# Input, first rows and result through SP's queue; the first weight chunk split ahead of the input's parts

## The diff under test

Both tiles of x, the gain row, the identity and the shift row are now loaded by SP, in this order, and SP's weight loads follow behind them in the same queue without a wait for x. The two rows come as two loads, so VectorE waits for the second one by itself, ahead of the last pass of the norm. ScalarE takes a square root of a constant before it waits for x. On ScalarE and on VectorE the first weight chunk is split ahead of the parts of x, the second chunk behind them as before. The result is stored by SP, behind all weight loads, and no longer by GpSimd.

```diff
--- before.py
+++ after.py
@@ -371,7 +371,10 @@
                 sp.dma_start(raw[:, c.raw, 0:c.width], stream[c.n, :, 0:c.width]).then_inc(landed[c.raw], 16)
 
             for t in range(T):
-                sp.wait_ge(sem(f"x_in{t}"), 16)
+                sp.dma_start(r[:, t, :], x_in[t * P:(t + 1) * P, :]).then_inc(sem(f"x_in{t}"), 16)
+            sp.dma_start(bc[:, 0, :], rows_in[0, :].partition_broadcast(P)).then_inc(sem("rows0"), 16)
+            sp.dma_start(ident, consts[:, CONST_AT["ident"][0]:CONST_AT["ident"][1]]).then_inc(sem("ident_in"), 16)
+            sp.dma_start(bc[:, 1, :], rows_in[1, :].partition_broadcast(P)).then_inc(sem("rows1"), 16)
             n = 0
             while n < NCHUNK:
                 if any(n == AT[f] for f in ("f0", "f1", "f2", "f3")):
@@ -384,6 +387,10 @@
                 else:
                     load(Chunk(n))
                     n += 1
+            for t in range(T):
+                sp.wait_ge(sem("final"), t + 1)
+                sp.dma_start(out[t * P:(t + 1) * P, :], r[:, t, :]).then_inc(sem("stored"), 16)
+            sp.wait_ge(sem("stored"), 16 * T)
 
 
         @block.gpsimd
@@ -391,17 +398,11 @@
             pool.memset(eps[:, 0:1], LN_EPS).then_inc(sem("eps_set"), 1)
             pool.memset(eps[:, 1:2], RMS_EPS).then_inc(sem("eps_set"), 1)
             pool.memset(half[:, :], -0.5).then_inc(sem("half_set"), 1)
-            for t in range(T):
-                pool.dma_start(r[:, t, :], x_in[t * P:(t + 1) * P, :]).then_inc(sem(f"x_in{t}"), 16)
-
             def rows(n, count, free, value):
-                if free:
-                    pool.wait_ge(*at(free[0], free[1], value))
+                pool.wait_ge(*at(free[0], free[1], value))
                 pool.dma_start(bc[:, 0:count, :], rows_in[n:n + count, :].partition_broadcast(P)).then_inc(
                     sem(f"rows{n}"), 16)
 
-            rows(0, 2, None, 0)
-            pool.dma_start(ident, consts[:, CONST_AT["ident"][0]:CONST_AT["ident"][1]]).then_inc(sem("ident_in"), 16)
             pool.dma_start(cols[:, :], cols_in).then_inc(sem("cols_in"), 16)
             pool.wait_ge(*at("emb", "x", 1))
             pool.dma_start(cst[:, 0:CONST_AT["ident"][0]], consts[:, 0:CONST_AT["ident"][0]]).then_inc(sem("const_in"), 16)
@@ -519,10 +520,6 @@
             inverse_root(at("ncross", "sq", 1), rstd[:, 0:T], ((0, T, ss[:, 0:T], float(X_D) / D),), X_D * RMS_EPS)
             rows(11, 1, ("xo", "tr"), 4)
             root_of_x("n2")
-            for t in range(T):
-                pool.wait_ge(sem("final"), t + 1)
-                pool.dma_start(out[t * P:(t + 1) * P, :], r[:, t, :]).then_inc(sem("stored"), 16)
-            pool.wait_ge(sem("stored"), 16 * T)
 
 
         @block.tensor
@@ -1555,9 +1552,11 @@
                 split_mix(4)
 
             act.wait_ge(sem("eps_set"), 2)
+            act.activation(sd[:, 3:4], eps[:, 0:1], ACT.Sqrt)
             ln_roots("emb", (sem("x_in1"), 16))
+            advance(0)
+            split_x("emb")
             advance(LEAD - 1)
-            split_x("emb")
             act.wait_ge(sem("cols_in"), 16)
             for l in range(DEPTH):
                 mixer(l)
@@ -1738,6 +1737,8 @@
                                                   op0=sign, op1=ALU.mult))
                     dve.wait_ge(*at(stage, "sd", t + 1))
                     link(dve.reciprocal(rstd[:, t:t + 1], sd[:, t:t + 1]))
+                    if stage == "emb":
+                        dve.wait_ge(sem("rows1"), 16)
                     dve.scalar_tensor_tensor(out=x[:, t, :], in0=r[:, t, :], scalar=rstd[:, t:t + 1], in1=bc[:, 1, :],
                                              op0=ALU.mult, op1=ALU.add).then_inc(sem("x"), 1)
                 if stage in BY_TILE:
```

## What the kernel has to compute

```python
def first_block(x, ln_emb_g, ln_emb_b, w_in, ...):
    x = layer_norm(x, ln_emb_g, ln_emb_b)
    for l in range(2):
        x = layer_norm(ALPHA * x + hybrid_mixer(x, w_in[l], ...), ln1_g[l], ln1_b[l])
        f = swiglu(x, ...) if l == 0 else moe_swiglu(x, ...)      # 8 experts, 2 for each row
        x = layer_norm(ALPHA * x + f, ln2_g[l], ln2_b[l])

def second_block(x, mem, positions, ...):                         # a second block of five parts
    x = x + 0.5 * swiglu(rmsnorm(x), ...)
    x = x + mixer(rmsnorm(x), positions)                          # gating and dilated attention
    x = x + memory_cross_attention(rmsnorm(x), rmsnorm(mem))
    x = x + 0.5 * swiglu(rmsnorm(x), ...)
    return rmsnorm(x, final_norm)
```

## The kernel as it stood

| what | before |
|---|---|
| median of three runs (lowest to highest) | 2126.33 us (2123.05 to 2126.62) |
| the profiled execution's own time, and its span | 2124.94 us, 2123.2 us |
| TensorE's matmuls busy | 2021.8 us, 95% of the span |
| VectorE busy, ScalarE busy | 1510.3 us (71%), 1238.6 us (58%) |
| the chain that ended last: TensorE, VectorE, ScalarE | 90%, 6%, 3% |
| the first product starts | 21.24 us |

### Profiler output for the unedited kernel

The page is one execution under the profiler, slowest core; times in us unless marked ns, Lnnn a source line. Parts: engine busy times, 40 slices in busy tenths (PEclk is TensorE's granted clock), DMA queues, the critical chain, the costliest instruction groups (busy, mean ns, idle before and its releaser), DMA issues.

```text
span 2123.2 us, 26423 instructions
## 1 busy us (share of the span) xinstructions
PE 2021.8 (95%) x9638; PEld 1684.8 (79%) x9638; DVE 1510.3 (71%) x1515; ACT 1238.6 (58%) x1288; POOL 98.0 (5%) x99
## 2 busy tenths in 40 slices
PE   6989998997999999999999999998999999989997
PEld 6877887876888888888888888876788798777886
DVE  5675455667899899989889998997555555545453
ACT  5444444544777777777777777765544444434433
POOL 1000000001000000000000000130200030000000
PEclk9999999997999999999999999999999999999999
DMA  7337554335999999999999999997555443434550
GB/s 315 112 128 279 184 184 143 129 120 183 370 382 383 375 383 380 385 369 384 372 385 375 384 381 366 392 378 284 190 197 179 148 158 125 156 127 160 197 178 20
DMA packets 78662, 548.72 MB, mean 258 GB/s; under 512 B 8992, under 2 KB 8992, under 8 KB 16896
## 3 DMA queue, kind: packets, MB, share of 16 engines
q1 hardware_dynamic: 72864, 519.77, 65.4%
q0 software_dynamic: 5712, 27.77, 3.5%
HBM read 540.68 MB, written 10.49 MB: 260 GB/s over the span
## 4 chain that ended last, share of the span: by engine, by line
PE 90%; DVE 6%; ACT 3%; issue 1%; DMA 0%; POOL 0%; DVEq 0%; ACTq 0%; POOLq 0%
PE ps L532 28%; PE ps L534 27%; PE ps L533 27%; DVE wlo L1682 2%; PE ps L735 1%; ACT whi L1272 1%; PE ps L667 1%; DVE resid L1741 0%; PE ps L1013 0%; PE ps L1034 0%; DVE r L1737 0%; ACT xth L1290 0%; PE ps L1041 0%; PE ps L548 0%; PE ps L1058 0%
## 5 line engine op out<-in xcount | busy, mean ns | idle before, releaser
L1682 DVE TENSOR_TENSOR wlo<-raw,whi 128x2048 fp32r<-128x2048 f32 (+4 forms) x506 | 1148.6, 2273 | 342.7 <-ACT whi L1272 338.1
L1272 ACT ACTIVATE whi<-raw 128x2048 fp32r<-128x2048 f32 (+4 forms) x506 | 950.2, 1880 | 209.3 <-PE ps L534 206.5
L532 PE MATMUL ps<-whi,xth 128*128 128x512 f32 (+3 forms) x1888 | 750.6, 398 | 23.0 <-DVE wlo L1682 6.5
L534 PE MATMUL ps<-whi,xtl 128*128 128x512 f32 (+3 forms) x1888 | 731.1, 387 | 0.0
L533 PE MATMUL ps<-wlo,xth 128*128 128x512 f32 (+3 forms) x1888 | 729.7, 386 | 0.0
L532 PEld LDWEIGHTS ps<-whi,xth 128*128 128x128 f32 x1888 | 359.7, 190 | 94.6 <-issue 16.5
L534 PEld LDWEIGHTS ps<-whi,xtl 128*128 128x128 f32 x1888 | 359.4, 190 | 70.2
L533 PEld LDWEIGHTS ps<-wlo,xth 128*128 128x128 f32 x1888 | 360.4, 191 | 62.8
L532 PE MATMUL ps<-whi,hth 128*128 128x512 f32 (+2 forms) x736 | 287.5, 391 | 6.6 <-DVE htl L1799 4.5
L534 PE MATMUL ps<-whi,htl 128*128 128x512 f32 (+2 forms) x736 | 286.1, 389 | 0.0
L533 PE MATMUL ps<-wlo,hth 128*128 128x512 f32 (+2 forms) x736 | 285.0, 387 | 0.0
(11 more groups left out here) (321 smaller groups left out, 1238.6 us busy)
## 6 DMA issues: line engine op xcount, KB each, us to landing
raw<-in_stream SPq DMA_DIRECT2D x475, 1024.0 KB, 7.0
raw<-in_stream SPq DMA_DIRECT2D x16, 768.0 KB, 4.4
bc<-in_rows POOLq DMA_DIRECT2D x5, 1024.0 KB, 5.1
slot_rows<-in_blank POOLq DMA_DIRECT2D x7, 512.0 KB, 8.8
kc<-slot_rows POOLq DMA_DIRECT2D x7, 512.0 KB, 9.0
sum_rows<-r POOLq DMA_DIRECT2D x7, 512.0 KB, 8.5
raw<-in_stream SPq DMA_DIRECT2D x4, 832.0 KB, 5.0
raw<-in_stream SPq DMA_DIRECT2D x4, 640.0 KB, 3.9
```

The source lines that it names most:

```text
L532: pe.matmul(o, ah, bh, start=start, stop=False, skip_group_check=True)
L534: return pe.matmul(o, al, bh, start=False, stop=stop, skip_group_check=True)
L1272: act.activation(whi[:, c.split, 0:c.width], raw[:, c.raw, 0:c.width], ACT.Copy).then_inc(hi_done, 1)
L1682: dve.tensor_tensor(wlo[:, c.split, 0:c.width], raw[:, c.raw, 0:c.width], f32(whi[:, c.split, 0:c.width]), ALU.subtract).then_inc(lo_done, 1)
```

## On the chip

Change in run time: -0.40%.

The changed kernel takes 2117.93 us (median of six runs, 2115.18 to 2120.3) where the kernel before took 2126.47 us beside it (six runs, 2123.05 to 2128.19): 8.5 us less, a ratio of 0.9960 with a 95% interval of 0.9949 to 0.9971. The profiled executions differ by 8.7 us in their spans.

The account below looks back on a forecast made before the run. Behind the start, TensorE carries 90% of the chain, so early gains should reach the end nearly whole; 1.3 + 1.6 + 3.2 + 0.6 = 6.7 us saved (0.32%), giving 2119.6 us, range 2115.5 to 2124.0.

Parts of the forecast that it names:

- x sooner: Start, x's load: SP issues at once, so x lands 0.9 to 1.8 us sooner, say 1.3.
- The norm: First layer norm: early root moves both table loads into the wait for x; VectorE alone needs 7.0 us, 1.6 saved.
- The order of the splits: Norm's end to first product: only one part of x is left to split, about 2.5 us instead of 5.75, 3.2 saved.
- The end: Last store: SP issues it in less than GpSimd's 0.53 us, after 0.81 us idle; worth about 0.6 us.
- Weights sharing with x and the rows: Start: weights share DMA engines with x and rows, norm starts several microseconds later, about 2131 us; slower given 0.05.
- The loss through the large constants: Before the third chunk: VectorE awaits large constants; some gain may be lost if they don't arrive earlier; no size given.

## Looking back

### Why the forecast of the time held, though two of its steps missed

The change saves 8.5 us (2126.47 to 2117.93), and the main cause, some 4.5 us of it, lies at the end of the program: with the store moved to SP, a drain of GpSimd no longer stands behind the last transfer. The next largest, 3.2 us, is the new order of the first splits. The forecast was 6.7 us less (2119.6 us, range 2115.5 to 2124.0). Its direction was right, and the measured time lies in its range, but two terms of its sum were mis-sized, the end too small by 3.95 us and the norm too large by 1.15.

- **x sooner: 1.3 us forecast, about 1.05 measured.** SP issues at 0.74 us what GpSimd issued from 1.37 on, and VectorE starts on x at 5.89 instead of 6.94. The forecast's bounds of 0.9 and 1.8 hold.

- **The norm: 1.6 us forecast, 0.45 measured. This step failed.** It counted from x's landing to the end of the norm's last pass, took the two table loads of ScalarE (1.28 us each) as what held the norm, and VectorE's own work, 7.0 us, as all that would be left once an early square root had moved them ahead of x. But the kernel before already showed another wait at the same place: VectorE's first pass idled 1.30 us for the gain row's DMA, and after the change, with a single table load left and that at 0.74 us, it idles 1.06 us for it. With the gain row replaced by ones written on the chip, the norm took 7.08 us behind x's landing, the forecast's figure; with the row loaded, it takes 8.1. With the early root alone taken out again, the norm's passes took 5.87 us instead of 5.51, so that the root is worth about 0.35 us as long as the row is late. The Trainium skill ("ScalarE activation tables: per-element evaluation and per-set limits", section "What a function is on this engine") puts a switch between two functions' sets at one table load of 1283 ns; the trace's 1.28 us agree, and the run without the early root shows how little of two such loads was on the path.

- **The order of the splits: 3.2 us forecast, 3.19 measured.** The forecast let VectorE split the first weight chunk while TensorE turns x, and then one part of x instead of four, and the trace shows just that: from the end of the norm to the first product it took 5.75 us and takes 2.56. With the parts of x ahead of the first chunk again, the first product started 3.99 us later and the span was 4.2 us longer, with a ratio of 0.9976 to the kernel before instead of 0.9960: within the scatter, the microseconds ahead of the first product are passed on whole through 9,600 matmuls. That run also shows that the order on ScalarE has a share: with the second chunk ahead of x's parts, ScalarE waits for that chunk's data until 14.10 us and turns to x only at 15.59.

- **The end: 0.6 us forecast, 4.55 measured. This step failed, too.** It looked at the store alone, which SP should issue in less time than GpSimd, and there it was right: from the last pass to the end of the wait for the data it took 3.32 us before and takes 2.69. (Of the 0.81 us for which GpSimd idled ahead of its last store, all but 0.30 was the pass itself, still running.) What it left out came behind: in the kernel before 4.2 us passed at the end with no engine and no DMA busy, because GpSimd, once released from its wait for the store, drained for 3.91 us before it reported its end. After the change GpSimd does that at 1922 us, unseen, while SP's drain behind the store takes 0.007 us. With the store alone put back to GpSimd the drain (3.58 us) and the slower landing were back, and the time rose to 2121.0 us (0.9977 of the kernel before, where the changed kernel has 0.9960). With SP storing and GpSimd merely waiting for the store as well, the drain (3.42 us) was back by itself, and the time was 2120.18 us (0.9975). So of the 4.55 us some 0.6 belong to the issue and the landing of the store, and the rest to what GpSimd does behind its last wait (3.45 us in the run in which that alone was put back). The Trainium skill ("DMA: Bandwidth & Descriptors", section "Issuing engines are not separate DMA queues") says that starting DMAs on several engines saves only the sequencers' time for starting them. For the transfer itself these traces agree: from the end of the last issue to the end of the wait it took 2.48 us before and takes 2.32. The program gained more than the issuing time all the same, and the measurement decides: which engine is the last to wait was worth 3.45 us with the same store.

- **Weights sharing with x and the rows, the strongest way to a slower kernel (2131 us), did not happen.** The forecast saw weights that no longer wait for x take DMA time from x and the two rows and delay the norm. x landed sooner than before. With the weights held back until both rows had landed, the first pass started at 8.34 us instead of 8.48, and the first product 2.06 us later, since the first chunk then came late.

- **The loss through the large constants did not happen either, but it was near.** VectorE awaits them before it splits the third chunk, and the forecast left open whether they would come earlier. VectorE went on at 24.02 us instead of 25.06; the third chunk's low part was done at 26.3, and TensorE turned to that chunk at 27.6. TensorE is busy through the whole stretch from 20 to 40 us.

That the forecast came within 1.7 us of the measured time is in part luck: a miss of 1.15 in one direction stood beside one of 3.95 in the other and 0.5 of scatter, and the main cause of the saving was not in it. Why the gain row lands 2.6 us behind x, 512 KB at half the rate at which the weights move, stays open. The weights are not the reason, as the run with the weights held back shows. Nor is it a rate that all such rows have: the shift row, as large, lands 1.46 us behind the gain row, and in the kernel before both rows, in one load, landed 2.83 us behind x. With the gain row left out, the shift row landed 2.6 us behind x in its place. Whether a row issued ahead of x would be there in time was not tried.

### What to carry to other kernels

Count the time behind the last transfer as part of the path: look in the trace which engine is still finishing where no engine and no DMA is busy (here GpSimd, for 3.91 us). The cure here was to let an engine with a short end (SP) issue and await the last store, while GpSimd has nothing left to wait for. Before a wait is taken off an engine, look for the second wait at the same place: the idle time in the row of the consumer (here 1.30 us for the gain row) warns that part of the first will not come back (0.45 us came of the 1.6 forecast). In this kernel, which TensorE bounds, what was won ahead of the first product reached the end; so give the first product's inputs their order by what it needs first, one chunk and one part.

### What the runs showed of the hardware

GpSimd drained for 3.4 to 3.9 us behind its last work (3.91 in the kernel before, 3.58 and 3.42 in the two runs that put the drain back to the end; after the change 4.20, of which 3.45 lie behind its last computation), while SP's drain behind the store took 0.007 us. The page's busy rows don't count it; it shows as a stretch behind the store in which the busy columns of all engines and the share of the DMA are zero. The last drains of TensorE, VectorE and ScalarE took 4.29, 1.33 and 0.33 us after the change, but theirs run while their own last instructions do, and end with them. What GpSimd does in its drain no run here shows; at the start of the program its drain took 0.17 us. The Trainium skill ("VectorE: DVE Perf Modes", section "The DRAIN you can't avoid") puts the drains around a kernel at about 12 ns on all five engines. SP's is of that size; GpSimd's is not in any of these runs, all of which use GpSimd's own DMA queue, and whether a kernel that doesn't use it has the same drain was not tried.
